# A transformer block with gathered experts on one core: a rate limit on row tiles, and new costs in the order of VectorE's work

### Which function is being tuned?

```python
a = rmsnorm(h, g); z = a @ W_in            # GLU input | q | k | v | gate logits
yC = silu(layernorm(depthwise_conv31(glu(zc)))) @ w_conv_out
yA = sliding_window_attention(q, k, v, sinks) @ w_attn_out
h = h + (sigmoid(gC) * yC + sigmoid(gA) * yA) @ w_out
xn = rmsnorm(h, g2); q = xn @ w_q          # 8 heads x 2 halves x 128
s1, i1 = top_k(q_half0 @ keys0, 16); s2, i2 = top_k(q_half1 @ keys1, 16)
top_s, pos = top_k(s1[:, None] + s2[None, :], 16)      # per token and head
idx = i1 * 128 + i2 at pos; gates = softmax(top_s)
hid = einsum("tkd,td->tk", u_tab[idx], xn)             # k = 8 x 16 = 128 rows per token
h = h + einsum("tk,tkd->td", gelu(hid) * gates, v_tab[idx])
out = rmsnorm(h, g3)
```

### What does the change do?

Row tiles in the second pass now draw on a budget: 2.5 tiles for each weight unit of estimated time, of which at most 7 unused tiles are carried forward. Taps and dense operations have new estimated costs, and the estimated time of the dense operations is moved by a delay that comes from attention (0.6 us for each visit of the second pass). Ranking is expected one unit later. The choice for block 1 needs only that block 0's heads have been chosen, not that its u tiles are through; the buffer of top scores is doubled for that.

```diff
-HEAD_STEPS = 14
+ROWS_PER_UNIT = 2.5
+VISIT_US = 0.6
...
-        tops = sb("tops", [P, PH, TOPK])
+        tops = sb("tops", [P, 2, PH, TOPK])
...
             def u_row(m, n):
+                nonlocal used
+                used += 1
...
             def v_row(m, n, last):
+                nonlocal used
+                used += 1
...
                         choose(0, h + 1)
+                        heads_of_0 = h + 2
...
-                passed = m
...
             def until(t):
 
-                nonlocal turns
+                nonlocal turns, budget, upto
+                budget = min(budget, float(RING)) + max(0.0, ROWS_PER_UNIT * (t - upto) / g2.unit_us)
+                upto = max(upto, t)
                 while clock < t:
                     turns += 1
-                    if (turns % 5 and step_taps()) or step_rows() or step_taps():
+                    before = used
+                    if (turns % 5 and step_taps()) or (budget > 0 and step_rows()) or step_taps():
+                        budget -= used - before
                         continue
                     break
...
-                    yield (g.t + 100) / 960
+                    yield (g.t + 205) / 960
...
-                us, fast = g.unit_us, g.t / 960 + 0.16
+                us, fast, late = g.unit_us, g.t / 960 + 0.2, 0.0
...
-                per = us / g.visits
+                per = us / g.visits + VISIT_US * g.n
...
+                late = visits_of(g) * per - 16 * us
...
-                            until(u * us - 0.6 * us)
+                            until(late + u * us - 0.6 * us)
                             layer_norm(g, 2)
-                            dense_op(u * us - 0.6 * us, 8 * fast + g.t / 150)
+                            dense_op(late + u * us - 0.6 * us, 8 * fast + g.t / 150)
+                            late += us * 0.6
                         elif what == "branch":
-                            until(u * us)
+                            until(late + u * us)
                             products(g, branch, it)
-                            dense_op(u * us, (4 if branch else 2) * fast)
+                            dense_op(late + u * us, (4 if branch else 2) * fast)
...
-                        t = us * (U_OUT + 2 * og + 1 + (m + 1) / g.nb)
+                        t = late + us * (U_OUT + 2 * og + 1 + (m + 1) / g.nb)
...
-                    t = us * (U_PQ + 2 * it + 3)
+                    t = late + us * (U_PQ + 2 * it + 4)
                     if g.n:
                         until(t)
                     for b in range(2):
                         rank(g, 2 * it + b, 2 + b)
                     dense_op(t, 12 * g.nb * 0.29 + 1.4)
                     if g.n:
-                        while passed < 0:
+                        while heads_of_0 < PH:
                             step_rows()
                         choose(1, it)
                         chosen = it + 1
                         dense_op(t, 8.9)
```

More of the change, by code:

```diff
@@ L648, in choose @@
                 heads.did(v.max_index(sumi[:, 8:16], sumv[:, 8:16], cand2[:, :]))
-                heads.did(v.tensor_copy(tops[:, h, :], sumv[:, :]))
+                heads.did(v.tensor_copy(tops[:, m % 2, h, :], sumv[:, :]))
                 heads.wait()
@@ L667, in gate_shift @@
             def gate_shift(m):
-                gate_steps.did(v.tensor_copy(rs[:, 0, :], tops[:, :, 0]))
+                top = tops[:, m % 2, :, :]
+                gate_steps.did(v.tensor_copy(rs[:, 0, :], top[:, :, 0]))
                 gate_steps.wait()
-                v.tensor_tensor(tops[:, :, :], tops[:, :, :], rs[:, 0, :].unsqueeze(2).to_broadcast([P, PH, TOPK]),
-                                ALU.subtract).then_inc(sub_ready, 1)
+                v.tensor_tensor(top, top, rs[:, 0, :].unsqueeze(2).to_broadcast([P, PH, TOPK]), ALU.subtract)\
+                 .then_inc(sub_ready, 1)
             def gate_norm(m):
                 v.wait_ge(gexp_done, m + 1)
-                gate_steps.did(v.tensor_reduce(rs[:, 0, :], tops[:, :, :], AX.X, ALU.add))
+                gate_steps.did(v.tensor_reduce(rs[:, 0, :], tops[:, m % 2, :, :], AX.X, ALU.add))
                 gate_steps.wait()
@@ L678, in gate_norm @@
                 gate_steps.wait()
-                v.tensor_tensor(gates[:, :].rearrange("p (h k) -> p h k", h=PH), tops[:, :, :],
+                v.tensor_tensor(gates[:, :].rearrange("p (h k) -> p h k", h=PH), tops[:, m % 2, :, :],
                                 rs[:, 1, :].unsqueeze(2).to_broadcast([P, PH, TOPK]), ALU.mult).then_inc(gate_step, 1)
@@ L685, in h_of @@
                 return g.h[:, bi, :]
+            used = 0
+            budget = 0.0
+            upto = 0.0
             def u_row(m, n):
+                nonlocal used
+                used += 1
                 s, before = row_slot(m, 0, n)
@@ L719, in _ @@
             chosen = 0
-            passed = -1
+            heads_of_0 = 1
             ended = -1
@@ L727, in block_rows @@
             def block_rows(m):
-                nonlocal passed, ended
+                nonlocal heads_of_0, ended
                 g, bi = of_block(m)
@@ L947, in dense @@
             def dense(g):
-                nonlocal here, taps, clock, chosen
+                nonlocal here, taps, clock, chosen, upto
                 here = ("q",)
-                us, fast = g.unit_us, g.t / 960 + 0.16
+                us, fast, late = g.unit_us, g.t / 960 + 0.2, 0.0
                 glu_ok = [False] * 4
                 taps = all_taps(g, glu_ok)
-                clock = 0.0
+                clock = upto = 0.0
                 if g.n == 0:
@@ L1100, in gexp @@
                 act.wait_ge(sub_ready, m + 1)
-                act.activation(tops[:, :, :], tops[:, :, :], ACT.Exp).then_inc(gexp_done, 1)
+                act.activation(tops[:, m % 2, :, :], tops[:, m % 2, :, :], ACT.Exp).then_inc(gexp_done, 1)
             def gelu(m):
```

### What did one profiled run look like?

One profiled execution on the slowest core, in us unless ns is written; L12 is line 12 of the kernel. 1 busy time (PEld: TensorE's weight loads), 2 busy tenths in 40 slices (PEclk: granted clock), 3 DMA queues, 4 the chain that ended last, 5 costly groups with the idle time before them and its releaser, 6 DMA issues.

```text
span 3669.9 us, 23325 instructions
## 1 busy us (share of the span) xinstructions
PE 2170.4 (59%) x8363; PEld 1372.9 (37%) x8363; DVE 2809.8 (77%) x3528; ACT 266.3 (7%) x597; POOL 972.2 (26%) x1032
## 2 busy tenths in 40 slices
PE   8989988999999688899000265500026550003565
PEld 8988855655555357765000022200012220001221
DVE  2711394678987858766999988899998889998776
ACT  2120101320020000010000000000000000000000
POOL 0000031011222323200333333333333334333332
PEclk9999999999999898999555577755557775556777
DMA  8887896558889999952799999999999999999998
GB/s 284 270 297 241 277 393 257 173 206 294 301 311 407 417 360 416 398 210 69 323 428 427 427 427 428 427 411 427 427 418 427 427 427 416 427 427 428 427 427 342
DMA packets 371602, 1314.54 MB, mean 358 GB/s; under 512 B 20208, under 2 KB 237600, under 8 KB 238624
## 3 DMA queue, kind: packets, MB, share of 16 engines
q0 software_dynamic: 147456, 1073.81, 70.3%
q1 hardware_dynamic: 224032, 239.25, 19.8%
HBM read 1308.79 MB, written 4.19 MB: 358 GB/s over the span
## 4 chain that ended last, share of the span: by engine, by line
PE 45%; DMA 36%; DVE 14%; issue 2%; POOL 1%; ACT 1%; another core or an unknown queue 1%; DVEq 0%; POOLq 0%; SPq 0%; ACTq 0%
PE PS L326 33%; DMA ring<-in_peer_u,idx 17%; DMA ring<-in_peer_v,idx 14%; DVE ring L690 8%; PE PS L543 6%; PE PS L465 4%; DVE PS L701 3%; DMA raw<-in_w_out 2%; DMA raw<-in_w_in 1%; POOL ring L1281 1%; DMA B<-in_x 1%; PE PS L309 1%; DMA raw<-in_peer_w_q 0%; PE PS L368 0%
## 5 line engine op out<-in xcount | busy, mean ns | idle before, releaser
L543 PE MATMUL PS<-ring,O 128*128 128x512 f32 x768 | 557.7, 893 | 1359.8 <-DMA ring<-in_peer_v,idx 1359.8
L690 DVE SCALAR_TENSOR_TENSOR ring<-ring,PS 128x2048 f32<-128x2048 f32 x512 | 1160.5, 2285 | 52.1 <-DMA ring<-in_peer_u,idx 32.7
L701 DVE SCALAR_TENSOR_TENSOR PS<-ring,hact,PS 128x2048 f32<-128x2048 f32 x412 | 970.2, 2355 | 200.6 <-DMA ring<-in_peer_v,idx 144.0
L1281 POOL DMA_INDIRECT ring<-in_peer_u,idx x512 | 491.8, 960 | 1746.1 <-DVE ring L690 1210.5
L543 PEld LDWEIGHTS PS<-ring,O 128*128 128x128 f32 x768 | 213.5, 292 | 1703.3 <-DMA ring<-in_peer_v,idx 1442.2
L1281 POOL DMA_INDIRECT ring<-in_peer_v,idx x512 | 479.4, 936 | 922.0 <-DVE PS L701 427.2
L326 PE MATMUL PS<-B,raw 128*128 128x384 f32 x1856 | 621.3, 494 | 38.1 <-DMA raw<-in_w_in 37.0
L326 PEld LDWEIGHTS PS<-B,raw 128*128 128x128 f32 x1856 | 353.9, 193 | 287.5 <-DMA raw<-in_w_in 39.7
L326 PE MATMUL PS<-ring,raw 128*128 128x128 f32 x2880 | 335.3, 279 | 11.6 <-DMA raw<-in_peer_w_q 5.2
L326 PEld LDWEIGHTS PS<-ring,raw 128*128 128x128 f32 x2880 | 331.5, 196 | 14.1 <-DMA raw<-in_peer_w_q 5.3
L465 PE MATMUL PS<-raw,A 128*128 128x256 f32 x768 | 179.4, 398 | 31.7 <-DMA raw<-in_w_out 20.1
(11 more groups left out here) (217 smaller groups left out, 1190.3 us busy)
## 6 DMA issues: line engine op xcount, KB each, us to landing
raw<-in_w_in SPq DMA_DIRECT2D x116, 1024.0 KB, 6.3
raw<-in_w_out SPq DMA_DIRECT2D x32, 1024.0 KB, 7.9
raw<-in_peer_w_q SPq DMA_DIRECT2D x32, 1024.0 KB, 5.5
raw<-in_w_attn_out SPq DMA_DIRECT2D x16, 1024.0 KB, 6.3
raw<-in_w_conv_out SPq DMA_DIRECT2D x16, 1024.0 KB, 7.9
ring<-in_peer_u,idx POOLq DMA_INDIRECT x512, 14.5
ring<-in_peer_v,idx POOLq DMA_INDIRECT x512, 12.4
A<-in_x SPq DMA_DIRECT2D x3, 1024.0 KB, 9.7
```

Source lines behind the costliest of these rows:

```text
L543: ins = pe.matmul(PS[:, b, :], diag[:, j % DG, :], ring[:, s, b * 512:(b + 1) * 512], start=j == 0, stop=j == HK // VP - 1)
L690: v.scalar_tensor_tensor(out=ring[:, s, :], in0=ring[:, s, :], scalar=1.0, in1=xy, op0=ALU.mult, op1=ALU.mult, accum_out=hid[:, n:n + 1]). ...
L701: v.scalar_tensor_tensor(out=xy, in0=ring[:, s, :], scalar=hact[:, n:n + 1], in1=xy, op0=ALU.mult, op1=ALU.add).then_inc(slot_used[s], 1)
L1281: pool.indirect_dma_start(ring[:, s, :], None, table[0], bass.IndirectOffsetOnAxis(idx[:, m, n:n + 1], 0)).then_inc(gathered[s], 16)
```

### What were the times without the change?

| what | value |
|---|---|
| median time | 3669.18 us |
| the profiled execution's own time | 3671.65 us |
| its span | 3669.9 us |
| mean granted clock of TensorE | 0.785 |
| TensorE matmul busy | 2170.4 us (59%) |
| VectorE busy | 2809.8 us (77%) |
| GpSimd busy | 972.2 us (26%) |
| DMA moved | 1314.54 MB, mean 358 GB/s |
| of it the gathers' queue | 1073.81 MB |
| VectorE, u row tiles (L690) | x512, 1160.5 us, 2285 ns each |
| VectorE, v row tiles (L701) | x412, 970.2 us, 2355 ns each |
| VectorE, convolution taps of the second pass (L855) | x232, 128.2 us, 613 ns each |

### What happened to the run time?

Run time stayed within half a per cent, up by 0.48%.

The changed kernel took 3690.13 us (median of 5 runs, 3685.84 to 3691.64) against 3672.09 us before (5 runs): a ratio of 1.0048, with a 95% interval of 1.0034 to 1.0063. It is slower, by 18 us or 0.5%.

A forecast was written before the change was run, and what follows sets the result against it. The prediction took TensorE's dense pass, up to about 1750 us, and behind it the gathers at 427 GB/s as the bound. It summed 3669 - 70 + 98 = 3697 us, range 3655 to 3728 us.

The forecast's parts named there:

- What bounds the kernel: Whole kernel: TensorE's dense pass to about 1750 us, then gathers; end is pass end plus 2.46 us per row tile left.
- What the change gives: Dense pass: 2.5 tiles per unit let weights come in time; 42, some 20 and about 8 us, 70 us back.
- What it costs: Block 0's row tiles: about 216 placed before the first ranking, some 40 moved behind the pass, 98 us.
- The other side: Dense pass: DMA relief also mends first slices and clock; pass ends 115 us earlier, 3652 us; chance of faster 0.19.

### Why was the prediction right?

It said slower, 3697 us; 3690.13 us were measured. The mechanism was the forecast one, a shorter dense pass against tiles left behind it. Of the terms one was too large, and two came out right in part by luck. The parts:

- *What bounds the kernel.* The claim was that the end is the end of the dense pass plus 2.46 us for each row tile left. It holds in all six traces: from the first row tile of block 1 to the end of the execution it is 1910.1 us before, 1911.2 after, 1910.5 with the limit lifted, and at most 1912.4 in the other three; what differs is when that point comes. The price of 2.46 us was right partly by luck. The forecast took it from the gathers (1.05 MB at 427 GB/s), but the tiles left of block 0 are paced by VectorE, which runs all of that block's v tiles itself at 2.36 us and some 0.1 us between two: 33 of them took 81.04 us, 2.46 us each, and GpSimd waited for VectorE before each gather. The two paces happen to be alike.

- *What the change gives.* The claim was 70 us back, because 2.5 tiles per unit leave the DMA room for the weights. The pass ended 70.8 us sooner (last indices at 1686.0 us instead of 1756.7). With the limit lifted and the new costs kept, it ended at 1762.2 us and the kernel took 3675.8 us; with the limit kept and the old costs, it ended at 1667.0 us. So the limit is the cause of the gain, and the new costs are not. That the sum came out is luck, since the parts did not: 8 us were counted at the start of the pass, and 3.3 were found; 42 us in the convolution branch, where 25.1 were found, since 17.8 us went to two new stalls and the slow units behind them between 1142 and 1181 us; 20 us in the output product, which became 42.4 us shorter.

- *What it costs.* The claim was 40 tiles behind the pass for 98 us. It was 34 tiles for 83.5 us. This step was mis-sized: the count started the second pass with an empty reserve, though in the program the first pass's calls of the same routine have filled it to 7 tiles, so that 32 and not 25 tiles may stand before the GLU. That the query units take none, because their estimated 20.74 us exceed the 20.736 us of two units, was right. The sum lacked one small term: the addition that closes block 0, 2.3 us, moved behind the pass too. (The 1594 us at which the forecast had all 256 tiles done before the change are the end of this addition; the last tile ended at 1591.2 us.)

- *The other side.* The forecast gave a chance of 0.19 to a faster kernel, and as the strongest way there a pass 115 us shorter. It was 71 us shorter. TensorE's waits fell from 85 to 32 us, and the other 17 us came from units that no longer follow a wait.

**The main cause of the slower time:** 34 row tiles of block 0, which the kernel before had done inside the dense pass, now run behind it, one after the other, in 83.5 us, and outweigh the 70.8 us by which the limit shortens the pass. 83.5 + 2.3 - 70.8 = 15.0 us, against 15.1 us by which block 1 starts later, 16.2 us between the spans of the two profiled executions and 18 us in the medians. Shown twice: with 18 of the 34 tiles placed between the rankings (by charging the query units what they measure) and the limit kept, the kernel took 3650.3 us, faster than the kernel before; and with the limit at 3 tiles per unit, 11 tiles were left, the pass was 15.5 us longer than at 2.5, and it took 3646.4 us. The new costs of the rest are neutral in the time: with the limit and the old costs it took 3693.5 us, since 8 more tiles are left and the pass is 19 us shorter.

Two pages bear on this. The Trainium skill, in "DMA: Bandwidth & Descriptors", section "Anatomy of one DMA — SWDGE (gpsimd) path", gives the part of a transfer that grows with its size as bytes / 436e9; for one row tile that is, as an estimate, 2.40 us. From 1800 us on the gathers run at 427 GB/s, 2.46 us a tile, so this case's trace nearly agrees. In the kernel before, the granted clock was 1.00 in a stretch where TensorE was busy throughout and 0.85 in one where it was busy for 66.5 of 100 us, a mix of the levels 2.4 and 1.2 GHz. The Trainium skill, in "TensorE: Matmul & The Clock Gate", section "What's actually happening", says that a gate lets clock pulses through according to how busy the engine has been recently; the trace agrees. In the changed kernel the clock was 0.68 in the stall of 6.63 us that ends at 1167.24 us and 0.78 in the unit behind it, which took 13.56 us, and 1.00 in the next two, at 10.4 us each.

### What carries over to other kernels?

When two streams share the DMA, holding back the one that is not urgent does shorten the stage that is; but what is held back is a debt. Count what is left at the stage's end, price it at the rate of what follows, and put it into the idle time the stage still has before judging the limit (here 41.6 us of VectorE's waits in the query units, which took in 18 tiles of 44 us with 7 us coming out at the end). An order made from estimated costs leaves such idle time empty if its estimates are too high: the rankings and choices were charged 20.74 us and took 14.7. The kernel before has the same idle time (44.5 us of waits); charging its query units less was not tried, so how much of the lead of the 3650.3 us over it is the limit's is not known. The 3646.4 us with 3 tiles per unit need no such change.

### What did the runs show of the hardware?

Gathers and weights together came to 403 to 410 GB/s between 1100 and 1400 us with TensorE still at 87 to 96% busy (3 tiles per unit), and the dense pass was only 15.5 us longer than at 2.5 tiles. The GB/s of a stretch does not tell whether the weights come in time: with no limit in force, in the kernel before, TensorE was busy for 66.5 of 100 us at 393 GB/s, and with 3 tiles per unit for 96 at 403 GB/s. In the kernels before and after the change, a weight unit of the second pass that follows a wait of 3 to 10 us takes 12.2 to 13.6 us instead of 10.48, that is 2 to 3 us over the wait itself, which is why ending 53 us of waits gave 71 us.
